# One unit-length correction of the S5 rotation table at 32 columns, and small S5 inputs and last states moved as rows

### What does this kernel compute?

```python
z = rmsnorm(x, p['norm_mix']) @ p['w_in']       # 1024 -> 1536 columns, split among conv | attention | S5
# S5 group
step = jnp.exp(log_dt)[:, None]
a_bar = jnp.exp(lam * step)                     # lam = a_re + i a_im, one per group and state
b_bar = ((a_bar - 1.0) / lam)[:, :, None] * b_mat
bu = jnp.einsum('gph,blgh->blgp', b_bar, ug)
bu = bu.at[:, 0].add(a_bar[None] * h0)          # h0: state_ssm_re, state_ssm_im
_, h = lax.associative_scan(_linear_recurrence, (a_bar, bu), axis=1)
y = jnp.einsum('gop,blgp->blgo', c_mat, h).real + d * u
z = gelu(y); out = z * sigmoid(z @ w_glu + b_glu)
h_last = h[:, -1]                               # new_ssm_re, new_ssm_im of both streams
# then attention, x += mixed @ w_out, and the feed-forward block
```

### What does the change do?

The correction to unit length is made once, on the first 32 columns, between two doublings in the projection, and no longer in S5; GpSimd's table steps run in three of five weight tiles instead of one of two. Five small inputs are loaded as 8 rows each at the start of the projection into one 40-row tile (the time step is spread by a VectorE copy), turned by one TensorE transpose and copied by ScalarE. The last states are collected in one tile, turned by one transpose inside the gated unit, copied by ScalarE, and stored as four 8-row transfers.

```diff
@@ project_in, sync
+            load_ssm_small(sp, w, s5_inputs, s_small)
             for b in range(NB):
@@ project_in, gpsimd
-            turns = Turns(pool, s_s5turns, H, [H["et0"], H["et1"]])
+            turns = Turns(pool, s_s5turns, H)
...
-                if n >= 3 * MZ and n % 2 == 0:
-                    turns.step((n - 3 * MZ) // 2)
+                if n >= 3 * MZ and (n - 3 * MZ) * 3 % 5 < 3:
+                    turns.step((n - 3 * MZ) * 3 // 5)
@@ project_in, scalar
             ins.then_inc(s_tap_in, 1)
+            act.wait_ge(s_small_turned, 1)
+            act.activation(s5_inputs["small"][:], acc_b[1][:, 0:5 * PAIRS], ACT.Copy).then_inc(s_tap_in, 1)
@@ project_in, vector
             for k in range(KD):
                 x_rest(0, k)
+            dve.wait_ge(s_small, 16 * SMALL_LOADS)
+            dve.tensor_copy(s5_inputs["rows"][0:PAIRS, :].rearrange("p (g s) -> p g s", g=2),
+                            s5_inputs["log_dt"][:].unsqueeze(2).to_broadcast([PAIRS, 2, STATE])).then_inc(s_small_wide, 1)
             dve.wait_ge(s_taps, 48)
-            dve.wait_ge(s_tap_in, 1)
+            dve.wait_ge(s_tap_in, 2)
@@ project_in, tensor
             ins.then_inc(s_tapt, 1)
+            pe.wait_ge(s_small, 16 * SMALL_LOADS)
+            pe.wait_ge(s_small_wide, 1)
+            pe.transpose(acc_b[1][:, 0:5 * PAIRS], s5_inputs["rows"][:], ident[0:5 * PAIRS, 0:5 * PAIRS]).then_inc(s_small_turned, 1)
             for b in range(NB):
@@ inputs
+def load_ssm_small(sp, w, I, sem):
+    sp.dma_start(I["log_dt"][:], w["ssm_log_dt"].rearrange("(p g) -> p g", g=2), allow_slow_non_contiguous=True).then_inc(sem, 16)
+    for i, of in enumerate(("ssm_a_re", "ssm_a_im", "state_ssm_re", "state_ssm_im")):
+        rows = slice((i + 1) * PAIRS, (i + 2) * PAIRS)
+        sp.dma_start(I["rows"][rows, :], w[of].rearrange("(p g) s -> p (g s)", g=2)).then_inc(sem, 16)
...
     if step < 2:
-        sp.dma_start(I["are"][half, :], pair_views(w["ssm_a_re"], g), **slow).then_inc(sem, 16)
-        sp.dma_start(I["aim"][half, :], pair_views(w["ssm_a_im"], g), **slow).then_inc(sem, 16)
-    elif step < 4:
-        sp.dma_start(I["ldt"][half, :], w["ssm_log_dt"].rearrange("(p g) -> g p", g=2)[g:g + 1, :].to_broadcast([STATE, PAIRS]),
-                     **slow).then_inc(sem, 16)
-        sp.dma_start(I["h0r"][half, :], pair_views(w["state_ssm_re"], g), **slow).then_inc(sem, 16)
-        sp.dma_start(I["h0i"][half, :], pair_views(w["state_ssm_im"], g), **slow).then_inc(sem, 16)
-    elif step < 6:
         for to, of in ((I["b_re"], "ssm_b_re"), (I["b_im"], "ssm_b_im")):
...
@@ Turns
-    def refine(self, q, part):
-        pairs = slice(q * QUARTER, (q + 1) * QUARTER)
-        e = [e[:, pairs, :] for e in self.E]
-        t0, t1 = (t[:, 0:QUARTER * NC_P].rearrange("p (a c) -> p a c", a=QUARTER) for t in self.et)
+    def unit_length(self, n, part):
+        e = [e[:, :, 0:n] for e in self.E]
+        t0, t1 = (t[:, 0:PAIRS * n].rearrange("p (a c) -> p a c", a=PAIRS) for t in self.et)
...
+        elif i < 6:
+            self.unit_length(32, i % 2)
+        elif i < 10:
+            n = 32 if i < 8 else 64
             self.double(n, 0, PAIRS, i % 2)
@@ ssm
-        fin = [m.sb("fin_re", [P, 2, PAIRS]), m.sb("fin_im", [P, 2, PAIRS])]
+        fin = m.sb("fin", [P, 2, 2, PAIRS])
+        fin_rows = I["rows"][0:4 * PAIRS, :]
...
-            sp.wait_ge(s_half, 2)
+            sp.wait_ge(s_fin_row, 1)
             for i, part in enumerate(("re", "im")):
                 for j, stream in enumerate("ps"):
-                    for g in range(2):
-                        sp.dma_start(pair_views(out[f"new_ssm_{part}_{stream}"], g), fin[i][g * STATE:(g + 1) * STATE, j, :],
-                                     **slow).then_inc(s_fin_out, 16)
-            sp.wait_ge(s_fin_out, 16 * 8)
+                    rows = slice((2 * i + j) * PAIRS, (2 * i + j + 1) * PAIRS)
+                    sp.dma_start(out[f"new_ssm_{part}_{stream}"].rearrange("(p g) s -> p (g s)", g=2), fin_rows[rows, :]).then_inc(s_fin_out, 16)
+            sp.wait_ge(s_fin_out, 16 * 4)
...
-            at = z_at(T_GATE)
-            turns = Turns(pool, s_turns, H, [Z[:, at + i * QUARTER * NC_P:at + (i + 1) * QUARTER * NC_P] for i in range(2)])
-            for q in range(4):
-                for part in range(2):
-                    turns.refine(q, part)
...
+                    if n == 5:
+                        act.wait_ge(s_fin, 1)
+                        act.activation(fin_rows, bank[7][0:4 * PAIRS, 0:P], ACT.Copy).then_inc(s_fin_row, 1)
...
-                dve.wait_ge(s_turns, 12 * (h + 1))
...
+                    if n == 4:
+                        pe.transpose(bank[7][0:4 * PAIRS, 0:P], fin[:].rearrange("p i j q -> p (i j q)"), ident[:]).then_inc(s_fin, 1)
```

More of the change, by code:

```diff
@@ L200, in project_in @@
         s_ct, s_crow, s_cout, s_s5 = m.sem("conv_turned"), m.sem("conv_rows"), m.sem("conv_out"), m.sem("s5_inputs")
+        s_small, s_small_wide, s_small_turned = m.sem("s5_small"), m.sem("s5_small_wide"), m.sem("s5_small_turned")
         s_s5act, s_s5ask, s_s5chain, s_s5turns = m.sem("s5_act"), m.sem("s5_ask"), m.sem("s5_chain"), m.sem("s5_turns")
@@ L345, in _ @@
                         act.wait_ge(s_s5, 16 * SSM_LOADS)
-                        act.activation(H["step"][:], s5_inputs["ldt"][:], ACT.Exp).then_inc(s_s5act, 1)
+                        act.activation(H["step"][:], s5_inputs["ldt"], ACT.Exp).then_inc(s_s5act, 1)
                     if (b, j) == (2, 2):
@@ L536, in alloc_ssm_inputs @@
     m = Mem(nc, ctx, "s5in")
-    I = {n: m.sb(n, [P, PAIRS]) for n in ("are", "aim", "ldt", "h0r", "h0i")}
+    I = {"rows": m.sb("rows", [5 * PAIRS, P]), "small": m.sb("small", [P, 5 * PAIRS]), "log_dt": m.sb("log_dt", [PAIRS, 2])}
+    for i, n in enumerate(("ldt", "are", "aim", "h0r", "h0i")):
+        I[n] = I["small"][:, i * PAIRS:(i + 1) * PAIRS]
     I.update({n: m.sb(n, [P, PAIRS, SGC]) for n in ("b_re", "b_im")})
@@ L541, in alloc_ssm_inputs @@
     return I
-SSM_LOADS = 19
-SSM_LOAD_STEPS = 9
+SMALL_LOADS = 5
+def load_ssm_small(sp, w, I, sem):
[3 more added lines that the diff above has]
+        sp.dma_start(I["rows"][rows, :], w[of].rearrange("(p g) s -> p (g s)", g=2)).then_inc(sem, 16)
+SSM_LOADS = 9
+SSM_LOAD_STEPS = 5
 def load_ssm_inputs(sp, w, I, sem, step):
@@ L553, in load_ssm_inputs @@
     if step < 2:
-        sp.dma_start(I["are"][half, :], pair_views(w["ssm_a_re"], g), **slow).then_inc(sem, 16)
-        sp.dma_start(I["aim"][half, :], pair_views(w["ssm_a_im"], g), **slow).then_inc(sem, 16)
-    elif step < 4:
-        sp.dma_start(I["ldt"][half, :], w["ssm_log_dt"].rearrange("(p g) -> g p", g=2)[g:g + 1, :].to_broadcast([STATE, PAIRS]),
-                     **slow).then_inc(sem, 16)
-        sp.dma_start(I["h0r"][half, :], pair_views(w["state_ssm_re"], g), **slow).then_inc(sem, 16)
-        sp.dma_start(I["h0i"][half, :], pair_views(w["state_ssm_im"], g), **slow).then_inc(sem, 16)
-    elif step < 6:
         for to, of in ((I["b_re"], "ssm_b_re"), (I["b_im"], "ssm_b_im")):
             sp.dma_start(to[half, :, :], w[of].rearrange("(p g) s h -> g s p h", g=2)[g]).then_inc(sem, 16)
-    elif step < 8:
+    elif step < 4:
         for dup in range(2):
@@ L569, in load_ssm_inputs @@
         sp.dma_start(I["dch"][:], w["ssm_d"].rearrange("(t p) -> p t", p=P), **slow).then_inc(sem, 16)
-TURN_AT = 203488
-SCALARS_TMP_AT = 207584
+TURN_AT = 204064
+SCALARS_TMP_AT = 208160
 SCALARS_AT = 210496
 TABLE_AT = 212960
-QUARTER = PAIRS // 4
 def alloc_ssm_scalars(nc):
@@ L612, in ssm_angles @@
     dve.wait_ge(s_act, 1)
-    dve.tensor_tensor(V["ar"], I["are"][:], V["step"], ALU.mult).then_inc(s_ask, 1)
-    chain.link(dve.tensor_tensor(V["th"], I["aim"][:], V["step"], ALU.mult))
+    dve.tensor_tensor(V["ar"], I["are"], V["step"], ALU.mult).then_inc(s_ask, 1)
+    chain.link(dve.tensor_tensor(V["th"], I["aim"], V["step"], ALU.mult))
     chain.link(dve.tensor_scalar(V["turns"], V["th"], 1.0 / (2 * np.pi), 12582912.0, ALU.mult, ALU.add))
@@ L663, in ssm_scalars @@
     tt(pw[1][:, 1, :], V["mag"], V["sin"], ALU.mult)
-    are, aim = I["are"][:], I["aim"][:]
+    are, aim = I["are"], I["aim"]
     chain.link(dve.tensor_scalar(V["nr"], pw[0][:, 1, :], 1.0, None, ALU.subtract))
@@ L695, with __init__ @@
 class Turns:
-    def __init__(self, pool, sem, H, et):
-        self.pool, self.chain, self.et = pool, Chain(pool, sem), et
+    def __init__(self, pool, sem, H):
+        self.pool, self.chain, self.et = pool, Chain(pool, sem), [H["et0"], H["et1"]]
         self.E = [H["e0"], H["e1"]]
@@ L748, in step @@
                 self.double(2 << i, 0, PAIRS, part)
-        elif i < 8:
-            n = 32 if i < 6 else 64
+        elif i < 6:
+            self.unit_length(32, i % 2)
+        elif i < 10:
+            n = 32 if i < 8 else 64
             self.double(n, 0, PAIRS, i % 2)
         else:
-            a = (i - 8) // 2 * (PAIRS // 2)
+            a = (i - 10) // 2 * (PAIRS // 2)
```

(9 more changed lines are left out.)

### What does the profiler show before the change?

How to read it: one execution, slowest core, us unless ns; L and a number is a source line. 1 busy time by engine, 2 the same in 40 slices (tenths; PEclk the granted TensorE clock), 3 DMA queues, 4 the chain that set the end, 5 groups by cost and what they waited for, 6 DMA issues and landing times.

```text
span 2421.6 us, 32520 instructions
## 1 busy us (share of the span) xinstructions
PE 2288.5 (95%) x12413; PEld 2107.8 (87%) x12413; DVE 1098.1 (45%) x2121; ACT 1006.8 (42%) x1653; POOL 1176.6 (49%) x616
## 2 busy tenths in 40 slices
PE   6998988799579999999999999999999999999998
PEld 6998976355479999999999999999899999999998
DVE  3687798377533245432435432345332344332212
ACT  4554541377334344343334343434343334343432
POOL 3444783135245555555454444444454444555554
PEclk9999998899689999999999999999999999999999
DMA  5544330451144443463333453333363333344443
GB/s 143 142 132 111 102 85 1 45 93 59 44 121 145 122 121 116 119 193 117 101 111 110 119 175 112 100 105 105 97 174 121 109 105 105 105 145 125 135 122 105
DMA packets 542830, 272.12 MB, mean 112 GB/s; under 512 B 107292, under 2 KB 535893, under 8 KB 542165
## 3 DMA queue, kind: packets, MB, share of 16 engines
q1 hardware_dynamic: 542677, 270.06, 39.7%
HBM read 252.65 MB, written 17.43 MB: 112 GB/s over the span
## 4 chain that ended last, share of the span: by engine, by line
PE 71%; DVE 2%; issue 1%; ACT 0%; POOL 0%; SPq 0%; DMA 0%; DVEq 0%; ACTq 0%
PE ffn_bank L138 23%; PE ffn_bank L139 23%; PE ffn_bank L140 23%; PE ffn_bank L2449 1%; PE ffn_bank L2538 1%; PE ffn_bank L2420 1%; DVE ffn_nv L2153 0%; POOL ffn_w_lo L1890 0%; DVE ffn_mt L2099 0%; ACT ffn_w_hi L1900 0%; DVE ffn_mt L2163 0%; DMA ahead_w_raw<-in_w_gate 0%; DVE ffn_xf_lo L2295 0%; PE ffn_bank L2461 0%; DVE ffn_bank L2264 0%
## 5 line engine op out<-in xcount | busy, mean ns | idle before, releaser
L1890 POOL TENSOR_TENSOR ffn_w_lo<-ahead_w_raw,ffn_w_hi 128x1024 fp32r<-128x1024 f32 (+1 forms) x380 | 888.7, 2341 | 914.6 <-ACT ffn_w_hi L1900 914.4
L138 PE MATMUL ffn_bank<-ffn_xf_hi,ffn_w_hi 128*128 128x386 f32 (+5 forms) x1760 | 628.2, 357 | 15.4 <-DVE ffn_xf_lo L2295 11.3
L139 PE MATMUL ffn_bank<-ffn_xf_lo,ffn_w_hi 128*128 128x386 f32 (+5 forms) x1760 | 622.1, 353 | 0.0
L140 PE MATMUL ffn_bank<-ffn_xf_hi,ffn_w_lo 128*128 128x386 f32 (+5 forms) x1760 | 621.2, 353 | 0.0
L1900 ACT ACTIVATE ffn_w_hi<-ahead_w_raw 128x1024 fp32r<-128x1024 f32 (+1 forms) x380 | 391.5, 1033 | 506.1 <-PE ffn_bank L140 310.0
L138 PEld LDWEIGHTS ffn_bank<-ffn_xf_hi,ffn_w_hi 128*128 128x128 f32 x1760 | 331.9, 189 | 31.3 <-issue 16.8
L139 PEld LDWEIGHTS ffn_bank<-ffn_xf_lo,ffn_w_hi 128*128 128x128 f32 x1760 | 333.1, 189 | 12.8 <-issue 0.7
L140 PEld LDWEIGHTS ffn_bank<-ffn_xf_hi,ffn_w_lo 128*128 128x128 f32 x1760 | 332.5, 189 | 12.2
L138 PE MATMUL ffn_bank<-ffn_h_hi,ffn_w_hi 128*128 128x384 f32 (+2 forms) x880 | 312.3, 355 | 3.9 <-DVE ffn_xT L2243 3.6
L139 PE MATMUL ffn_bank<-ffn_h_lo,ffn_w_hi 128*128 128x384 f32 (+2 forms) x880 | 310.9, 353 | 0.0
L140 PE MATMUL ffn_bank<-ffn_h_hi,ffn_w_lo 128*128 128x384 f32 (+2 forms) x880 | 310.0, 352 | 0.0
(11 more groups left out here) (360 smaller groups left out, 3148.5 us busy)
## 6 DMA issues: line engine op xcount, KB each, us to landing
ahead_w_raw<-in_w_gate SPq DMA_DIRECT2D x220, 256.0 KB, 3.3
ahead_w_raw<-in_w_up SPq DMA_DIRECT2D x220, 256.0 KB, 3.3
ahead_w_raw<-in_w_down SPq DMA_DIRECT2D x160, 256.0 KB, 3.2
pin_w_raw<-in_w_in SPq DMA_DIRECT2D x120, 256.0 KB, 3.5
ahead_w_raw<-in_w_out SPq DMA_DIRECT2D x160, 128.0 KB, 2.8
ahead_w_raw<-in_w_down SPq DMA_DIRECT2D x80, 192.0 KB, 2.7
pin_xrow<-in_x_prompt SPq DMA_DIRECT2D x15, 512.0 KB, 5.5
out_y_prompt<-ffn_yrow SPq DMA_DIRECT2D x15, 512.0 KB, 4.6
```

What stands on the lines that cost most here:

```text
L138: pe.matmul(out, w_hi, x_hi, start=first, stop=False)
L139: pe.matmul(out, w_hi, x_lo, start=False, stop=False)
L140: return pe.matmul(out, w_lo, x_hi, start=False, stop=last)
L1890: pool.tensor_tensor(w_lo[n % 3][:, 0:c], w_raw[n % 2][:, 0:c], w_hi[n % 3][:, 0:c].bitcast(F32), ALU.subtract).then_inc(s_lo, 1)
```

### How fast was the old version?

| what | value |
|---|---|
| median time | 2422.36 us |
| the profiled execution, its own time | 2423.39 us |
| its span | 2421.6 us |
| busy: PE, DVE, ACT, POOL | 2288.5, 1098.1, 1006.8, 1176.6 us |
| mean granted TensorE clock | 0.975 of full speed |
| first S5 instruction, first attention instruction | 334.55 us, 461.18 us |
| POOL: table corrected (L704, L735) | from 343.73 us to 385.14 us |
| DVE: products of `cd` (L882 to L887) | from 346.51 us to 363.57 us |
| SP: eight stores of last states issued | from 423.38 us to 433.80 us |

### What was expected?

TensorE and VectorE taking turns in S5 were taken to set the end. Gains and costs of 14 + 10.7 - 0.5 - 1.2 + 1, about 24 to 26 us, gave 2397 us, range 2389 to 2407.

### What happened to the run time?

Run time went down by 1.4%.

After the change the kernel takes 2389.85 us (median of four, 2387.03 to 2391.53), before it 2422.4 us: a ratio of 0.9864, interval 0.9847 to 0.9881, 32.6 us. The profiled executions differ by 33.3 us of span (2421.6 and 2388.3 us).

| stage | before | after | won |
|---|---|---|---|
| to the start of S5 | 334.5 | 330.3 | 4.2 us |
| S5 | 126.6 | 96.5 | 30.1 us |
| attention to the end | 1960.4 | 1961.4 | -1.0 us |

What follows compares the result with a forecast made beforehand.

Steps and rivals of the forecast that it cites:

- VectorE slowed by GpSimd, 14 us at the end: In S5, GpSimd's table correction beside VectorE slows rotation and `cd` products; moving it brings the end 14 us earlier.
- The element-wise last states, 10.7 us: In S5, eight 4-byte-element transfers hold up TensorE's instruction fetch; as rows they save 7.7 us gaps, 3 us low clock.
- steady drain: In S5, TensorE stands still until 440.4 us, when the over-full DMA engines have drained the last states' elements.
- Small inputs, a wash (1.2 us lost, 1 us given back): In the projection, the first product waits about 1.2 us for VectorE's copy and a transpose; row loads return perhaps 1 us.
- Costs in the gated unit, 0.5 us: In the gated unit, an added transpose, a copy and four short stores cost about 0.5 us.
- GpSimd's denser steps, none: In the projection, GpSimd's correction at 32 columns, about 4 us, sits in its slack behind the triple-buffered weights.
- The other side, 2428 us: Whole kernel: neither main gain comes, denser GpSimd steps make `w_lo` late, added 1.2 and 4 us stand alone; slower, chance 0.02.

### Why was the prediction right, and where it was off?

The kernel became faster by 32.6 us, where 25 us (2397 us, range 2389 to 2407) had been forecast. The main cause is that GpSimd no longer works on the rotation table beside VectorE in S5: with that part alone the kernel took 2401.07 us against 2419.09 us, and with GpSimd kept busy there on work that nobody uses, the changed kernel's S5 grew from 96.5 to 114.2 us.

That the time lies inside the range is in part luck. It is 0.85 us above the lower end, one of the four executions (2387.03 us) lies below it, and the terms missed to the same side. They added up to 24.0 us. In the traces they came to 17.9 us instead of 14, 12.4 us instead of 10.7, a loss of 0.1 us in the gated unit instead of 0.5, and 4.2 us won in the projection instead of 0.2 lost; 1.0 us was lost behind S5.

*VectorE slowed by GpSimd, 14 us at the end.* The mechanism was right: the operations fell to the lengths of the undisturbed half, and with them went TensorE's waits of 8.5 us for the output coefficients `cd` and of 5.8 us for the first half's states. The term was sized too small. Up to the second half's products with the states, S5 gained 17.9 us: 7.8 and 5.9 us of waits, as counted, and 4.2 us of clock behind them, for which the forecast, some 13 us of waits in its 14, left about 1 us. Before the change TensorE stood 8.5 us and then ran the `ks` products, which need `cd`, at a granted clock near 1.2 GHz. The view by stretches shows it for the kernel before and after:

```profile
364.00:371.00 7.00, 7.00 (x50) 3.45 (x49) 0.25 (x1) 0.31 (x1) 6.51 (x7) 0.61 0.00 0
```
```profile
351.60:356.10 4.50, 4.46 (x49) 2.93 (x50) 0.01 (x1) 0.08 (x1) 0.00 (x0) 1.00 0.00 0
```

0.61 and 1.00 are the clock, as a part of 2.4 GHz. After the stop of 0.8 us in the kernel after, the same products took 4.45 us to VectorE's rotation, not 7.13 us.

The Trainium skill, page "SBUF — State Buffer", section "Who interferes with whom", says that VectorE and GpSimd share one pair of SBUF ports under an exclusive lock, and that a VectorE instruction with two SBUF inputs contends with a GpSimd instruction that reads SBUF, not with one that only writes it. The trace of the kernel before agrees. These are operations of VectorE, and of GpSimd at the same time:

```profile
334.55 1.81 POOL L817 MEMSET s_g_re<- 128x2048 f32 x1 [7.47 <-POOLq L176]
334.59 1.23 DVE L882 TENSOR_TENSOR s_u<-s5sc_pw_re,s5sc_bb_re 128x1024 f32<-128x1024 f32 x1 [0.82 <-PEq L176]
...
372.67 2.29 DVE L912 TENSOR_TENSOR s_bs<-s_m_im,s5sc_e 128x1024 f32<-128x1024 f32 x1
373.96 3.88 POOL L704 TENSOR_TENSOR z_t<-s5sc_e 128x512 f32<-128x512 f32 x2
...
383.96 1.22 DVE L926 TENSOR_TENSOR s_g_re<-s_bs 128x16 f32<-128x16 f32 x1
```

Beside the memsets, which read nothing, a product of 128 x 1024 took 1.23 us, as it does alone; beside GpSimd's products it took up to 2.29 us, 1.9 times as long. Short operations suffered most: 1.22 us for 128 x 16, which took 0.17 us in the second half.

*The element-wise last states, 10.7 us.* Right in direction and nearly in size. With the states as rows alone the gap was gone, S5 12.2 us shorter and the kernel 9.3 us faster (2409.78 us). The reason given, that TensorE's instructions come late behind the elements, isn't shown, and two traces of three speak against its simple form. In each of the three kernels with all eight element-wise stores one packet on an instruction queue took 7.5 to 9.9 us; without the stores it took 1.0 to 1.2 us, and nobody stood. The DMA view counts a packet whole where it starts, so a narrow stretch dates it. Here is the packet in the kernel before (433.2 to 433.5 us), with the correction alone changed (416.6 to 416.8 us) and with the small inputs alone changed (428.3 to 428.5 us), and then, in the same order, ScalarE's operation that ended its longest stop for no named reason:

```profile
q8 instruction: 1, 0.02, 205.7%
q8 instruction: 1, 0.02, 244.4%
q8 instruction: 1, 0.02, 234.4%
```
```profile
440.73 0.39 ACT L861 ACTIVATE z_t<-s_bank 128x260 f32<-128x260 f32 x1 [10.56 <-remote]
418.79 0.39 ACT L860 ACTIVATE z_t<-s_bank 128x260 f32<-128x260 f32 x1 [3.47 <-remote]
435.93 0.39 ACT L877 ACTIVATE z_t<-s_bank 128x260 f32<-128x260 f32 x1 [5.90 <-remote]
```

"remote" is a signal whose sender the trace doesn't name. The packets took 9.9, 7.8 and 7.5 us, so they were in at about 443.2, 424.5 and 435.9 us. Only the third fits ScalarE's restart. In the other two, ScalarE and TensorE (440.42 and 419.32 us) went on more than 2 and 5 us before the packet was in, and in the kernel before ScalarE had stood since 430.2 us, 3 us before the packet started. Whose instructions it held, and whether an engine can go on before all of it is in, the trace doesn't say: what holds the engines up stays open.

The picture of a steady drain fell as well. The forecast had the elements drained when TensorE went on at 440.4 us, but 252 more of them started between 440 and 444 us; and half of the stores cost 0.3 us of S5, not half of the price. And the price varies: 12.3 us of S5 in the kernel before, 9.1 us with the small inputs alone changed (32.9 us from the second half's products to attention against 23.7 us), 5.6 us with the correction alone changed, by one trace of each. So the gains of the three parts alone, 18.0, 9.3 and 2.8 us, needn't add up to the whole; that they nearly do (30.1 us) is partly chance.

*Small inputs, a wash (1.2 us lost, 1 us given back).* This step failed. The loss was nearly read rightly: 1.0 us of wait for VectorE's copy, 1.7 us in all at the first tile. The gain was not seen. In the kernel before, the change to the second block of frames cost TensorE 2.8 us of idle time and a clock of 0.89; without the ten element-wise loads of 512 elements each both are gone. The projection came out 4.2 us earlier; with this part alone it was 3.8 us, and the kernel took 2.8 us less. In two more kernels with the changed kernel's projection it came out 2.9 us (half of the stores by element) and 5.3 us earlier (GpSimd kept busy in S5), so the size is known to a few us only. How the loads cost that much, through their elements or through their place in the queue, no run shows.

*Costs in the gated unit, 0.5 us, and GpSimd's denser steps, none.* The unit grew by 0.1 us; the steps made no wait that the changed kernel shows.

*The other side, 2428 us,* needed the gap not to come from the transfers, VectorE's slow operations not to come from GpSimd, and GpSimd's denser steps to make TensorE wait. None of the three was so.

### What carries over to other kernels?

An engine with slack isn't free to use its slack anywhere: work on GpSimd that reads SBUF belongs beside TensorE-bound stretches, not beside VectorE-bound ones, and the price shows by comparing the same operation with and without a neighbour. A long wait on TensorE can cost more than its length, since the products behind it may run at a lower clock, as they did here behind waits of 8.5 and 5.8 us (0.61 and 0.82 of 2.4 GHz); look at the granted clock of the stretch after each wait that goes. Count the elements of a transfer, not its bytes, and look for engines that stand for no named reason while the DMA engines are full. And date a suspect before it is blamed: a packet that is still under way when the engine goes on isn't what the engine waited for, unless a part of it was enough.

### What was not expected of the hardware?

A 4-byte store is cheap until many are under way. With four such transfers a packet took 7 ns on average. With eight, in the kernel before, the first ones went as fast: the DMA view from 424 to 427 us, the first 3 us in which packets start, has

```profile
q1 hardware_dynamic: 1940, 0.01, 29.4%
```

which is 29.4% of 16 x 3 us for 1940 packets, 7 ns each. From 425.2 to 445.4 us, which holds most of them, it has

```profile
q1 hardware_dynamic: 3696, 0.01, 86.4%
```

which is 86.4% of 16 x 20.2 us, 76 ns each; and in the last 5 us (436 to 441 us)

```profile
q1 hardware_dynamic: 420, 0.00, 164.2%
```

313 ns each. Over 100% of sixteen engines means that packets overlap, so these are times from start to end and not an engine's work. So the slowness set in some 3 us and 2000 packets after the first, about as many as the four transfers have in all. The engine that issues the transfers felt it too: its last pair of stores took 6.30 us to issue, the pair before it 1.31 us. What fills up, and whether it goes by count or by time, no run here shows.

The second surprise is that a program's instructions arrive in the midst of its run through the same DMA engines as the data, 153 packets and 2.06 MB over this kernel. One such packet took 7.5 to 9.9 us among the stores instead of 1.0 to 1.2 us. And stores which nobody waits for held up engines that had no data to wait for; by which way, stays open.
